# A new order for routing and loop entry in a mixture-of-experts layer

## The chip, the cores and the metric

One core of a Trainium2 chip runs the whole layer. The metric is the device time of one execution in microseconds, the median of three.

## What is computed

One encoder layer over 512 tokens of width 1024: a token mixer (a gated linear recurrence and differential attention, joined by gates and an output projection), a residual with two layer norms, then a mixture of experts. The change lies between the norm and the experts, so only that part is shown:

```python
def _moe(u, w_router, router_bias, we_gate, we_up, we_down, ws_gate, ws_up, ws_down):
    t = u.reshape(n, D)                                   # n = 512 tokens, D = 1024
    s = sigmoid(t @ w_router)                             # 64 experts
    sel = s + router_bias                                 # 8 groups of 8 experts
    grp_score = sum(top_k(groups of sel, 2))              # the 4 best groups stay
    sel = where(emask, sel, -inf); eidx = top_k(sel, 8)   # 8 experts for each token
    w = s[eidx] / sum(s[eidx]) * 2.5
    routed = sum over e of gate[:, e] * (silu(t @ we_gate[e]) * (t @ we_up[e])) @ we_down[e]
    shared = (silu(t @ ws_gate) * (t @ ws_up)) @ ws_down
    return routed + shared
```

## The kernel before

The kernel is one program with a hand-written instruction order for each engine; each engine takes its own queue in order, and semaphores join them. Tokens come in four tiles of 128.

Before the part in question the output projection (`project_out`, L1016) runs on TensorE, tile by tile, and VectorE adds the residual and makes two layer norms of each tile (`residual`, L1868 and L1871; `normed`, L1858 to L1862). The second norm writes `u_s`. GpSimd raises each variance to the power -1/2 (L717). TensorE transposes `u_s` (`transpose_u`, L1025), makes the router's logits (`route`, L1035) and the shared expert's gate/up product (`shared_up`, L1046), which is cut into 32 steps, eight for each tile, each step two matmul records of 512 columns. These steps fill TensorE's queue between the parts of the routing. ScalarE makes the scores (L1436), once three tiles' logits are there.

VectorE chooses the experts: token numbers and constant columns of a table (L1897 to L1912), group maxima (L1919), group ranks (L1921 to L1932), the eight best (L1934, L1935), `chosen` (L1936). Then come the weights (L1939 to L1942), their three bf16 parts in the table (L1944 to L1947), and a running count in the table's fourth column (L1950). TensorE sums `chosen` over tokens (`rank_tokens`, L1066 to L1069). From these sums VectorE makes a plan (L1956 to L2004) with two short returns to TensorE (`order_sums`, L1086 and L1089; `plan_row`, L1077 to L1080). The plan lists work items, each of two halves of up to 64 tokens of one expert, and the order in which the experts' weights are loaded. With the copy of the plan (L2004) the semaphore `route_ready` opens the loop on all engines.

There are 52 items here. For each one GpSimd copies the columns of the two experts (L769, L770), VectorE compares slot numbers (`pick_tokens`, L2012), TensorE picks tokens and weights (`pick_slots`, L1136), VectorE makes a row index (`token_index`, L2024) and weights (`token_weight`, L2034, L2036), GpSimd gathers the token rows by an indirect DMA (L749), TensorE transposes them (`transpose_rows`, L1145) and multiplies them by gate and up (`gate_up`, L1157), ScalarE and VectorE activate (L1484, L2057), TensorE transposes the result and projects it down (L1165, L1179), and GpSimd scatters it (L758). Each engine works some items ahead: picks three, indices and gathers two.

Weights come through a ring of four slots (`gu`, `down`). VectorE copies the first half of gate and up out of the ring (`take_gu`, L2049), ScalarE the second half (L1469) and the down projection (`take_down`, L1459); these copies free the slot (`gu_first`, `gu_second`, `down_taken`). SyncE issues the loads in order (`load_gu`, `load_down`). The first four loads need no plan, but the fourth waits for the end of the shared gate/up product, whose weights lie where its slot is.

Two of the four token tiles get their shared expert's output early: TensorE makes it (`shared_out`, L1127) from activations that VectorE made (`shared_acts`, L1892) and that TensorE and ScalarE transposed (`shared_transposed`, L1056; L1431), with `shared_early`, the shared down weights scaled by a gate vector (L1879). VectorE adds the output to `x1` (`shared_in_x1`, L2079). The semaphores between these two are quoted, since they tie two queues together:

```python
# TensorE, shared_out(t, half), t > 0
pe.wait_ge(x1_scaled, 2 * (t - 1) + half + 1)
# VectorE, shared_in_x1(t), for each half
dve.wait_ge(early_done, 2 * t + half + 1)
# VectorE, order at the loop's entry
take_gu(Item(0, 0, plan)); shared_in_x1(0); token_index(Item(0, 1, plan))
token_weight(Item(0, 1, plan)); pick_tokens(Item(0, 2, plan)); shared_in_x1(1)
# VectorE, then in item 0
token_index(item 2); pick_tokens(item 3); take_gu(item 1); activate(item 0); token_weight(item 2)
```

## Time and profile before

| | |
|---|---|
| median of three runs | 1331.9 us (1330.43 to 1335.65) |
| the profiled execution's own time | 1339.19 us |
| its span, first to last instruction | 1337.5 us |
| TensorE busy | 1273.0 us, 95% of the span |
| VectorE, ScalarE, GpSimd busy | 821.1, 705.3, 189.4 us |
| mean granted TensorE clock | 0.987 of full |
| DMA, mean over the span | 264 GB/s |

Times in the rows are microseconds from the first instruction, where not marked ns. PE is TensorE, DVE VectorE, ACT ScalarE, POOL GpSimd, SP SyncE; a q behind the name is the engine's queue. A row of an engine in time order merges instructions of one line that follow each other; in brackets stands how long the engine was idle before and what ended that. That name is inferred from semaphore events and can be one that only happened at the time. Register loads and branches do not count as busy.

### The profile page before, as it was taken

The numbers are of one execution on the slowest core, as the hardware profiler recorded it, in microseconds if no ns is written. First come the engines' busy times: TensorE is split into PE (matmuls) and PEld (weight loads), VectorE is DVE, ScalarE is ACT, GpSimd is POOL, SyncE is SP. The second block draws the span as 40 slices with busy tenths as digits, with TensorE's granted clock in tenths as the row PEclk, the third lists the DMA queues.
The fourth block names the chain that finished last, engine by engine and source line by source line (L and its number), as shares of the span: only waits on it lengthen the run. The fifth ranks groups of instructions, "written<-read, shape, count | busy, mean of one in ns | idle before, by whom it ended". The sixth has DMA issues, their size and how long they took to land.

```text
span 1337.5 us, 22107 instructions
## 1 busy us (share of the span) xinstructions
PE 1273.0 (95%) x6121; PEld 705.0 (53%) x6121; DVE 821.1 (61%) x1751; ACT 705.3 (53%) x938; POOL 189.4 (14%) x371
## 2 busy tenths in 40 slices
PE   2999999999999999999899999999899999989996
PEld 2778788877777787455333333333333333333332
DVE  6746778567888532687555555555455555545478
ACT  3346352334455321011577876777587777758711
POOL 1000000000011100221122221222121122212100
PEclk9899999999999999998999999999899999989999
DMA  8722446657932652443899999999999999999395
GB/s 319 236 63 95 149 135 220 220 203 210 277 100 63 217 192 78 166 166 134 268 331 369 354 380 376 380 377 374 374 381 373 377 376 373 390 382 372 105 386 234
DMA packets 138063, 353.65 MB, mean 264 GB/s; under 512 B 22526, under 2 KB 61559, under 8 KB 136994
## 3 DMA queue, kind: packets, MB, share of 16 engines
q1 hardware_dynamic: 119106, 303.05, 62.9%
q0 software_dynamic: 18912, 50.01, 10.5%
q8 instruction: 26, 0.43, 0.1%
q14 instruction: 19, 0.16, 0.0%
HBM read 326.08 MB, written 47.21 MB: 279 GB/s over the span
## 4 chain that ended last, share of the span: by engine, by line
PE 55%; DMA 33%; DVE 6%; SPq 3%; issue 2%; ACT 1%; POOL 0%; DVEq 0%; ACTq 0%; POOLq 0%
DMA gu<-in_we_up 28%; PE bank L859 10%; PE bank L861 9%; PE bank L860 9%; PE bank L1157 8%; PE bank L1016 4%; PE bank L1179 4%; DMA y_all<-y_rows 3%; SPq L610 2%; PE bank L925 2%; DVE acc_first L1578 1%; PE bank L949 1%; PE bank L1046 1%; PE bank L1145 1%; PE bank L936 1%
## 5 line engine op out<-in xcount | busy, mean ns | idle before, releaser
L1157 PE MATMUL bank<-gu_use,x_t 128*64 128x512 f32 x1664 | 370.2, 597 | 0.0
L1157 PEld LDWEIGHTS bank<-gu_use,x_t 128*64 128x64 f32 x1664 | 115.3, 137 | 218.1 <-issue 217.5
L1469 ACT ACTIVATE gu_use<-gu 128x1024 f32 x208 | 203.6, 1065 | 15.8 <-DMA gu<-in_we_up 15.8
L1459 ACT ACTIVATE down_use<-down 128x2048 f32 x103 | 191.6, 1921 | 0.0
L1179 PE MATMUL bank<-down_use,act_t 128*64 128x512 f32 x832 | 187.4, 592 | 0.0
L859 PE MATMUL bank<-h_hi,w_lo 128*128 128x512 f32 x448 | 184.7, 412 | 1.8 <-DVE h_lo L1600 1.0
L861 PE MATMUL bank<-h_hi,w_hi 128*128 128x512 f32 x448 | 176.2, 393 | 0.0
L860 PE MATMUL bank<-h_lo,w_hi 128*128 128x512 f32 x448 | 176.1, 393 | 0.0
L2049 DVE COPY gu_use<-gu 128x1024 f32 x208 | 130.4, 688 | 39.0 <-DMA gu<-in_we_up 19.8
L1595 DVE TENSOR_TENSOR w_lo<-stream,w_hi 128x1024 fp32r<-128x1024 f32 x72 | 88.0, 1222 | 101.6 <-ACT w_hi L1268 101.5
L2012 DVE TENSOR_TENSOR pick<-slot_id,places 128x512 bf16<-128x512 f32 x53 | 36.7, 693 | 146.8 <-POOL columns L770 146.7
L1179 PEld LDWEIGHTS bank<-down_use,act_t 128*64 128x64 f32 x832 | 59.6, 137 | 119.0 <-issue 119.0
L749 POOL DMA_INDIRECT x_rows<-u_rows,row_index x52 | 53.8, 1034 | 441.9 <-PE bank L1145 389.1
L859 PEld LDWEIGHTS bank<-h_hi,w_lo 128*128 128x128 f32 x448 | 85.0, 190 | 26.6 <-issue 7.6
L1484 ACT ACTIVATE silu<-bank 128x256 f32<-128x256 f32 x52 | 20.1, 387 | 145.4 <-PE bank L1157 145.4
L861 PEld LDWEIGHTS bank<-h_hi,w_hi 128*128 128x128 f32 x448 | 84.9, 190 | 18.8
L860 PEld LDWEIGHTS bank<-h_lo,w_hi 128*128 128x128 f32 x448 | 85.2, 190 | 17.4 <-issue 1.7
L1268 ACT ACTIVATE w_hi<-stream 128x1024 fp32r<-128x1024 f32 x72 | 75.9, 1054 | 30.3 <-PE bank L861 25.8
L2024 DVE TENSOR_SCALAR row_index<-bank 64x1 int32<-64x1 f32 x104 | 23.5, 226 | 83.7 <-PE bank L1136 81.5
L2072 DVE TENSOR_TENSOR y_item<-bank,g_row 128x512 f32<-128x512 f32 x104 | 66.9, 686 | 6.4 <-PE bank L1179 5.5
L1477 ACT ACTIVATE x_t<-bank 128x512 f32<-128x512 f32 x104 | 56.2, 597 | 4.9 <-PE bank L1145 4.9
L1145 PE MATMUL bank<-ident,x_rows 128*128 128x128 f32 x416 | 57.4, 283 | 0.0
(315 smaller groups left out, 1616.7 us busy)
## 6 DMA issues: line engine op xcount, KB each, us to landing
gu<-in_we_gate SPq DMA_DIRECT2D x128, 512.0 KB, 6.5
gu<-in_we_up SPq DMA_DIRECT2D x128, 512.0 KB, 8.8
down<-in_we_down SPq DMA_DIRECT2D x64, 1024.0 KB, 9.2
stream<-in_w_in SPq DMA_DIRECT2D x28, 1024.0 KB, 7.7
ada_w<-in_w_ada POOLq DMA_DIRECT2D x8, 2048.0 KB, 9.5
y_rows<-zeros SPq DMA_DIRECT2D x8, 2048.0 KB, 16.0
y_all<-y_rows SPq DMA_DIRECT2D x8, 2048.0 KB, 17.0
ada_first<-in_w_ada SPq DMA_DIRECT2D x16, 512.0 KB, 10.6
```

The source lines that it names most:

```text
L859: nc.tensor.matmul(o, w_lo[s][:, k, :], hi[:, k, :], start=(k == 0), stop=False)
L860: nc.tensor.matmul(o, w_hi[s][:, k, :], lo[:, k, :], start=False, stop=False)
L861: last = nc.tensor.matmul(o, w_hi[s][:, k, :], hi[:, k, :], start=False, stop=(k == KD - 1))
L1145: last = nc.tensor.transpose(bank[2 + k // 4][:, k % 4 * P:(k % 4 + 1) * P], x_rows[item.par][:, k * P:(k + 1) * P], ident[:, :])
L1157: last = nc.tensor.matmul(bank[item.par][rows, :], x_t[:, k, rows], gu_use[h][:, :, k, :], start=(k == 0), stop=(k == KD - 1))
L1179: last = nc.tensor.matmul(bank[5 + half][rows, :], act_t[:, f, rows], down_use[h][:, f, cols], start=(f == 0), stop=(f == FE - 1))
L1268: nc.scalar.activation(w_hi[n % 2][:, :, :], stream_of(group), ACT.Copy).then_inc(whi_ready, 1)
L1459: nc.scalar.activation(down_use[h][:, :, :], down[:, bass.ds(slot, 1), :, :].rearrange("p o k n -> p (o k) n"), ACT.Copy).then_inc(down_ta ...
L1469: last = nc.scalar.activation(gu_use[h][:, b, KD // 2:KD, :], gu[:, bass.ds(slot, 1), b, KD // 2:KD, :] .rearrange("p o k n -> p (o k) n") ...
L1595: V.tensor_tensor(w_lo[n % 2][:, :, :], stream_of(group), w_hi[n % 2][:, :, :].bitcast(F32), ALU.subtract).then_inc(wlo_ready, 1)
L2049: last = V.tensor_copy(gu_use[h][:, b, 0:KD // 2, :], gu[:, bass.ds(slot, 1), b, 0:KD // 2, :].rearrange("p o k n -> p (o k) n"))
L2072: last = V.tensor_tensor(y_item[item.par][:, cols], bank[5 + half][:, :], g2_row[:, cols], ALU.mult)
```

## The change

Nothing that is computed changes, only which engine does it and in which order.

- VectorE: the block of token numbers and constant columns (L1897 to L1912) runs ahead of the first residual; `branch` gets another place in memory for that.
- The product that scales `shared_early` goes from VectorE to GpSimd, behind the sixth of GpSimd's eight powers.
- The choice becomes a function, `choose`, which is called for three tiles and then for the fourth.
- The three bf16 parts of the weights become two copies on ScalarE and two subtractions on GpSimd, joined by semaphores.
- TensorE: `rank_tokens`, `order_sums` and `plan_row` have fewer shared steps between and before them; twelve steps instead of seven stand behind `plan_row`. The row transposes of item 0 stand ahead of all `shared_out`, and `shared_out(1, ...)` behind the gate/up product of item 0.
- ScalarE: the copies of the transposed shared activations come after its register loads for the plan. VectorE: two shared activations before the plan is copied; the index and weights of item 1 ahead of `take_gu(0)`.
- Registers are cleared before the wait for the plan, and GpSimd loads its ten in three lots.

```diff
-        branch = at("branch", 202, [P, T])
+        branch = at("branch", 198, [P, T])
         wo_w = [at("wo_w0", 142, [P, KD, 512]), at("wo_w1", 38, [P, KD, 512])]
...
         root_ready = sem("root_ready")
+        weight_ready, part_ready, rest_ready = lam_dot, lam_exp, zeros_ready
         out_ready = sem("out_ready")
...
-            def start(self, most=None):
+            def clear(self):
                 for registers in self.registers.values():
...
                         self.engine.reg_mov(register, 0)
+            def start(self, most=None):
                 self.load(0, range(max(self.first, 0), self.last + 1 if most is None else most))
...
-            def start_rest(self, least):
-                self.load(0, range(least, self.last + 1))
+            def start_rest(self, least, most=None):
+                self.load(0, range(least, self.last + 1 if most is None else most))
...
                 last_rstd(n)
+                if n == 2 * NT - 3:
+                    pool.wait_ge(early_in, 16)
+                    pool.wait_ge(vectors_in, 64)
+                    for f in range(FE):
+                        last = nc.gpsimd.tensor_tensor(shared_early[:, f, :], shared_early[:, f, :], g2_row[:, :], ALU.mult)
+                    last.then_inc(early_scaled, 1)
+            pool.wait_ge(part_ready, 2)
+            nc.gpsimd.tensor_tensor(rest[:, :, :], weight[:, :, :], table[:, :, :, 4], ALU.subtract).then_inc(rest_ready, 1)
+            pool.wait_ge(part_ready, 3)
+            pool.wait_ge(rest_ready, 2)
+            nc.gpsimd.tensor_tensor(table[:, :, :, 6], rest[:, :, :], table[:, :, :, 5], ALU.subtract).then_inc(rest_ready, 1)
+            pool.wait_ge(rest_ready, 3)
...
             pool.wait_ge(rows_cleared, 1)
+            plan = Plan(pool, (ITEM_E,), 0, 4)
+            plan.clear()
             pool.wait_ge(route_ready, 1)
-            plan = Plan(pool, (ITEM_E,), 0, 4)
             plan.start(2)
             expert_columns(Item(0, 0, plan))
-            plan.start_rest(2)
+            plan.start_rest(2, 4)
             expert_columns(Item(0, 1, plan))
             gather(Item(0, 0, plan))
+            plan.start_rest(4)
             gather(Item(0, 1, plan))
...
             route(3)
-            shared_up(1, range(1, KD))
+            shared_up(1, range(1, 6))
+            rank_tokens()
+            shared_up(1, range(6, KD))
             shared_up(2, range(0, 2))
-            rank_tokens()
-            shared_up(2, range(2, 7))
             order_sums()
-            shared_up(2, range(7, KD))
-            shared_up(3, range(0, 1))
+            shared_up(2, range(2, 4))
             plan_row()
-            shared_up(3, range(1, 5))
+            shared_up(2, range(4, KD))
...
                 wait(pe, actt_ready, item.n)
+                if isinstance(item.n, int) and item.n == 0:
+                    pe.wait_ge(sh_act_t, NT)
                 for f in range(FE):
...
             pick_slots(Item(0, 0, None))
-            for t in range(NT - 1):
+            for t in range(2):
                 shared_transposed(t)
-                shared_up(3, range(5 + t, 6 + t))
+                shared_up(3, range(2 * t, 2 * t + 2))
             pick_slots(Item(0, 1, None))
+            shared_transposed(2)
+            shared_up(3, range(4, KD))
+            transpose_rows(Item(0, 0, None))
+            shared_transposed(3)
             for half in range(2):
                 shared_out(0, half)
-            shared_transposed(3)
-            shared_out(1, 0)
-            transpose_rows(Item(0, 0, None))
-            shared_out(1, 1)
-            pe.wait_ge(sh_act_t, NT)
...
                 if first:
+                    for half in range(2):
+                        shared_out(1, half)
                     transpose_rows(item.ahead(1))
...
             score_out(NT - 1)
-            for t in range(NT - 1):
+            for t in range(2):
                 shared_silu_out(t)
-            for t in range(NT - 1):
-                shared_acted_out(t)
-            shared_silu_out(NT - 1)
+            act.wait_ge(weight_ready, 2)
+            nc.scalar.activation(table[:, :, :, 4], weight[:, :, :], ACT.Copy).then_inc(part_ready, 1)
+            act.wait_ge(rest_ready, 2)
+            nc.scalar.activation(table[:, :, :, 5], rest[:, :, :], ACT.Copy).then_inc(part_ready, 1)
+            shared_silu_out(2)
...
+            plan = Plan(act, (ITEM_L,), -1, 2)
+            plan.clear()
             act.wait_ge(route_ready, 1)
-            plan = Plan(act, (ITEM_L,), -1, 2)
             plan.start()
+            for t in range(NT - 1):
+                shared_acted_out(t)
+            shared_silu_out(NT - 1)
+            x_out(Item(0, 0, plan))
             shared_acted_out(NT - 1)
-            x_out(Item(0, 0, plan))
             act.wait_ge(sh_done, NT)
...
-            blocked = lambda row: row.rearrange("p (k q) -> p k q", k=KD)
-            for t in range(NT):
-                if t == NT - 1:
-                    dve.wait_ge(early_in, 16)
-                    for f in range(FE):
-                        last = V.tensor_tensor(shared_early[:, f, :], shared_early[:, f, :], g2_row[:, :], ALU.mult)
-                    last.then_inc(early_scaled, 1)
-                for half in range(2):
-                    residual(t, half)
-                link(normed(2 * t, x1[:, t, :], x1[:, t, :], ln1g_row[:, :], ln1b_row[:, :]))
-                normed(2 * t + 1, blocked(u_s[:, t, :]), by_feature(x1[:, t, :]), blocked(sc2_row[:, :]),
-                       blocked(sh2_row[:, :])).then_inc(u_ready, 1)
-            flat = lambda a: a[:, :, :].rearrange("p t e -> p (t e)")
-            def shared_acts(t):
-                dve.wait_ge(sh_silu, t + 1)
-                V.tensor_tensor(shared_acted[t][:, :], bank[SHARED_BANK[t]][:, DE:2 * DE], shared_silu[t][:, :], ALU.mult
-                                ).then_inc(sh_act, 1)
-            gs, rank, pen = (per_group[:, n, :, :] for n in range(3))
             dve.wait_ge(ids_ready, 2)
...
+            blocked = lambda row: row.rearrange("p (k q) -> p k q", k=KD)
             for t in range(NT):
-                dve.wait_ge(score_ready, t + 1)
-                link(V.tensor_tensor(select[:, t, :], score[:, t, :], route_bias[:, :], ALU.add))
-                for g in range(NG):
-                    last = V.max(top[:, t, g, :], select[:, t, g * EG:(g + 1) * EG])
-            link(last)
...
-                link(V.max(top_e[:, :], allowed[:, t, :]))
-                link(V.match_replace(struck[:, t, :], top_e[:, :], allowed[:, t, :], 2 * MASKED))
+                for half in range(2):
+                    residual(t, half)
+                link(normed(2 * t, x1[:, t, :], x1[:, t, :], ln1g_row[:, :], ln1b_row[:, :]))
+                normed(2 * t + 1, blocked(u_s[:, t, :]), by_feature(x1[:, t, :]), blocked(sc2_row[:, :]),
+                       blocked(sh2_row[:, :])).then_inc(u_ready, 1)
+            flat = lambda a: a[:, :, :].rearrange("p t e -> p (t e)")
+            def shared_acts(t):
+                dve.wait_ge(sh_silu, t + 1)
+                V.tensor_tensor(shared_acted[t][:, :], bank[SHARED_BANK[t]][:, DE:2 * DE], shared_silu[t][:, :], ALU.mult
+                                ).then_inc(sh_act, 1)
+            def choose(first, end):
+                tiles, count = slice(first, end), end - first
+                gs, rank, pen = (per_group[:, n, tiles, :] for n in range(3))
+                for t in range(first, end):
+                    dve.wait_ge(score_ready, t + 1)
+                    link(V.tensor_tensor(select[:, t, :], score[:, t, :], route_bias[:, :], ALU.add))
+                    for g in range(NG):
+                        last = V.max(top[:, t, g, :], select[:, t, g * EG:(g + 1) * EG])
+                link(last)
+                link(V.tensor_tensor(gs, top[:, tiles, :, 0], top[:, tiles, :, 1], ALU.add))
+                higher, same = above[:, tiles, :, :], equal[:, tiles, :, :]
+                other, own = bcast(gs, 2, NG), bcast(gs, 3, NG)
...
+                link(V.tensor_scalar(pen, rank, TOPG - 0.5, MASKED, ALU.is_gt, ALU.mult))
+                by_group = lambda a: a[:, tiles, :].rearrange("p t (g e) -> p (t g) e", e=EG)
+                spread_g = lambda a: bcast(a.rearrange("p t g -> p (t g)"), 2, EG)
+                link(V.tensor_tensor(by_group(allowed), by_group(select), spread_g(pen), ALU.add))
+                for t in range(first, end):
+                    link(V.max(top_e[:, :], allowed[:, t, :]))
+                    link(V.match_replace(struck[:, t, :], top_e[:, :], allowed[:, t, :], 2 * MASKED))
+            choose(0, NT - 1)
+            choose(NT - 1, NT)
             V.tensor_scalar(flat(chosen), flat(struck), 1.5 * MASKED, None, ALU.is_lt).then_inc(chosen_ready, 1)
...
             link(V.reciprocal(route_sum[:, 1, :], route_sum[:, 0, :]))
-            link(V.scalar_tensor_tensor(out=weight[:, :, :], in0=weight[:, :, :], scalar=ROUTED,
-                                        in1=bcast(route_sum[:, 1, :], 2, NE), op0=ALU.mult, op1=ALU.mult))
-            link(V.tensor_copy(table[:, :, :, 4], weight[:, :, :]))
-            link(V.tensor_tensor(rest[:, :, :], weight[:, :, :], table[:, :, :, 4], ALU.subtract))
-            link(V.tensor_copy(table[:, :, :, 5], rest[:, :, :]))
-            V.tensor_tensor(table[:, :, :, 6], rest[:, :, :], table[:, :, :, 5], ALU.subtract)
+            V.scalar_tensor_tensor(out=weight[:, :, :], in0=weight[:, :, :], scalar=ROUTED,
+                                   in1=bcast(route_sum[:, 1, :], 2, NE), op0=ALU.mult, op1=ALU.mult).then_inc(weight_ready, 1)
...
+            for t in range(2):
+                shared_acts(t)
             dve.wait_ge(item_row, 1)
...
-            for t in range(NT - 1):
-                shared_acts(t)
             plan = Plan(dve, (ITEM_L,), 0, 2)
+            plan.clear()
             pick_tokens(Item(0, 0, plan))
+            shared_acts(2)
+            plan.start()
             token_index(Item(0, 0, plan))
...
             pick_tokens(Item(0, 1, plan))
+            token_index(Item(0, 1, plan))
+            token_weight(Item(0, 1, plan))
             shared_acts(NT - 1)
-            plan.start()
             dve.wait_ge(sh_done, NT)
...
             shared_in_x1(0)
-            token_index(Item(0, 1, plan))
-            token_weight(Item(0, 1, plan))
             pick_tokens(Item(0, 2, plan))
```

## Rows read from the trace of the kernel before

**Rows 1.** Chain that ended last, in time order (start us, us, what), around 765 us.
```profile
765.02 1.81 ACT down_use L1459
...
772.66 9.39 DMA gu<-in_we_up
```

**Rows 2.** SyncE's waits from 640 to 765 us (us in total, times, longest).
```profile
SPq L618 <- ACT down_use L1459: 12.7, 4, 6.3
SPq L453 <- ACT gu_use L1469: 9.0, 3, 3.7
```

**Rows 3.** Engines' busy us by stretch; last three columns: granted clock, DMA share, GB/s.
```profile
620.00:622.00 2.00, 0.92 (x3) 0.09 (x1) 1.79 (x8) 0.00 (x0) 0.00 (x0) 1.00 0.00 0
626.00:628.00 2.00, 2.00 (x9) 1.08 (x7) 0.79 (x2) 0.00 (x0) 0.00 (x0) 0.50 0.00 0
...
690.00:765.00 75.00, 75.00 (x400) 29.35 (x398) 41.91 (x110) 58.06 (x66) 16.02 (x37) 1.00 0.97 350
```

**Rows 4.** VectorE in time order: start us, us, line, operation [idle before, releaser].
```profile
537.82 0.69 DVE L1868 SCALAR_TENSOR_TENSOR branch<-bank,g_row 128x512 f32<-128x512 f32 x1 [5.55 <-PE bank L1016]
...
583.67 2.35 DVE L1879 TENSOR_TENSOR shared_early<-shared_early,g_row 128x1024 f32<-128x1024 f32 x2
...
598.94 0.16 DVE L1897 CAST token_f<-token_id 128x4 f32<-128x4 int32 x1
...
602.59 0.23 DVE L1917 TENSOR_TENSOR select<-score,route_bias 128x64 f32<-128x64 f32 x1
...
606.01 0.23 DVE L1917 TENSOR_TENSOR select<-score,route_bias 128x64 f32<-128x64 f32 x1 [0.91 <-ACT score L1436]
...
607.20 0.42 DVE L1924 TENSOR_TENSOR above<-per_group 128x256 f32<-128x256 f32 x1
...
610.17 0.23 DVE L1934 MAX8 top_e<-allowed 128x8 f32<-128x64 f32 x1
...
612.50 0.29 DVE L1936 TENSOR_SCALAR chosen<-struck 128x256 f32<-128x256 f32 x1
...
614.41 0.67 DVE L1944 CAST table<-weight 128x256 bf16<-128x256 f32 x1
...
617.24 1.34 DVE L1950 TENSOR_TENSOR_SCAN table<-per_expert,token_y,chosen 128x64 bf16<-128x64 f32 x4
618.24 0.39 DVE L1956 TENSOR_SCALAR one_int<-bank 128x64 int32<-128x64 f32 x1
...
627.17 0.55 DVE L2004 CAST items<-bank 1x384 int32<-1x384 f32 x1 [1.49 <-PE bank L1080]
...
648.38 0.46 DVE L2024 TENSOR_SCALAR row_index<-bank 64x1 int32<-64x1 f32 x2
```

**Rows 5.** TensorE in time order, same columns.
```profile
605.56 7.94 PE L1046 MATMUL bank<-shared_gu,u_t 128*128 128x512 f32 x18
...
616.41 4.51 PE L1046 MATMUL bank<-shared_gu,u_t 128*128 128x512 f32 x10
...
627.00 5.71 PE L1046 MATMUL bank<-shared_gu,u_t 128*128 128x512 f32 x8
...
647.43 7.09 PE L1157 MATMUL bank<-gu_use,x_t 128*64 128x512 f32 x32
...
657.80 7.09 PE L1157 MATMUL bank<-gu_use,x_t 128*64 128x512 f32 x32
...
1195.25 8.27 PE L1157 MATMUL bank<-gu_use,x_t 128*64 128x512 f32 x32
```

**Rows 6.** GpSimd in time order; the second follows eight register loads.
```profile
590.64 1.51 POOL L717 TENSOR_TENSOR rstd<-rstd,minus_half 128x1 f32<-128x1 f32 x1 [8.27 <-DVE rstd L1858]
...
632.57 0.19 POOL L769 COPY places<-place 128x4 f32 x1 [2.95 <-issue]
```

**Rows 7.** GpSimd by line and shape: busy us, mean ns, idle before.
```profile
L709 POOL TENSOR_TENSOR square<-yb 128x512 f32<-128x512 f32 x8 | 8.3, 1041 | 100.3 <-DVE yb L1810 100.3
```

**Rows 8.** The first gather of token rows, issued at 634.2 us: issue to landing.
```profile
DMA to landing us min/median/max: 4.8/4.8/4.8
```

17 lines of the change are left out of this document (5 added, 12 removed).

## The prediction, made before the result was known

> **What bounds the kernel now.** I read four views. First the chain that ended last: from the front to the expert loop it runs through TensorE, at 765 us it still goes through an engine (ScalarE's copy of a down projection, which frees a ring slot), and only then turns into back to back weight transfers [rows 1]. Second, SyncE's waits: from 640 to 765 us it waits 12.7 and 9.0 us for ring slots that ScalarE frees, 21.7 us in seven waits [rows 2]; the DMA engines are 0.97 busy in the last 75 us of that [rows 3]. So the transfers of the loop's first ten items are released by the items, and what shifts these items shifts the DMA stream behind them. Third, the engines in time order between 598 and 658 us: the plan is out (`route_ready`) at 627.17 + 0.55 = 627.72 us [rows 4], the first item's gate/up product starts at 647.43 and the second's at 657.80, 10.37 us apart [rows 5]. Fourth, the clock: TensorE is busy only 0.92 of 2 us at 620 and is then granted 0.50, its 1.2 GHz level, at 626 [rows 3]. The change has to be judged at the second item, because from there on the order of the loop is the same in both kernels.
>
> **Part 1: up to the chosen experts.** The block that makes token numbers and the constant columns takes 602.59 - 598.94 = 3.65 us on VectorE. It moves to where VectorE idles 5.55 us for the first output projection [rows 4]; its inputs come from GpSimd right after the last input projection, so I cost it at nothing there. Were that cover gone it would delay the first tile by at most 3.65 us, and TensorE, not VectorE, paces that stretch. The scaling of `shared_early`, 2.35 us of VectorE [rows 4], goes to GpSimd. I cost it by the nearest row, 1.04 us for 128x512 [rows 7], so 4 x 1.04 = 4.2 us for 2 x 128x1024. It fits ahead of the seventh rstd power, before which GpSimd idles 8.27 us [rows 6]. Bounds: nothing, and 4.2 us if it were not covered. VectorE gains nothing from it, for the last tile's choice waits for ScalarE's score until 606.01 us [rows 4] and that follows TensorE's queue, which is unchanged.
>
> A rule weighed here, which the sum does not need: the Trainium skill (GPSIMD Engine Reference, Specifications) says GpSimd shares its SBUF interfaces with VectorE and contends with VectorE instructions that have two SBUF inputs, and these run beside the moved product. The row above shows 1.04 us each, and no run of this case yet shows the product beside them. By the rule the 4.2 us would stretch, towards the 8.27 us of cover; the last normalisation would be late only beyond that.
>
> With that block gone, three tiles choose in the wait for the last score: 598.9 to 606 us holds it (3.4 us of group maxima from 602.59, then the common part below). What is left after 606.01 was 612.79 - 606.01 = 6.78 us for four tiles. For one tile, six operations on 64 instead of 256 elements cost 0.23 instead of 0.42 (-1.1), and three top-eight searches fewer cost (612.50 - 610.17)/4 = 0.58 each (-1.75): 3.9 us, so the choice is out at 609.9, 2.9 us earlier [rows 4].
>
> **Part 2: choice to plan.** The three weight parts leave VectorE: 617.24 - 614.41 = 2.83 us [rows 4]. They become two copies on ScalarE and two subtractions on GpSimd, about 0.5 us each by the row of 1.04 us for 512 elements [rows 7] with semaphores between, done near 618; the table is wanted only after the plan, near 623. Bounds: 0 to 1 us. What remains is 1.6 us to the weights and 1.0 us of scans, so VectorE could read the ranks at 612.6. TensorE reaches the rank sums five shared steps (10 matmuls of 7.94/18 = 0.44 us) after 605.56, at 609.9, and they end 616.41 - 612.79 = 3.6 us after the choice at most, 613.2 [rows 5]. So the read at 618.24 comes at 613.2: 5.0 us gained. The plan arithmetic is the same. TensorE's queue ahead of the plan row is shorter (two steps) and at full clock, so some of the 1.49 us that VectorE waited for that row [rows 4] goes too; two shared products (0.8) come in there. `route_ready` at 621.9, 5.8 us earlier.
>
> **Part 3: plan to the first item.** Twelve shared steps now stand behind the plan instead of seven: (12-7) x 0.88 = 4.4 us back onto TensorE, against the half-rate stretch that before paid here (eight matmuls in 5.71 instead of 3.5 us [rows 5]). One register load costs 2.95/8 = 0.37 us [rows 6], and ScalarE's six, 2.2 us, now stand ahead of its copies of the shared activations, so TensorE waits some 1.2 us for the bank of the first. Written out from a plan row ending at 620.8: four shared steps, 624.3; the first pick, a transpose, two steps and the wait, 628; two steps, the second pick, a transpose and the last four steps, 633.7. The gather, issued near 628.8 after VectorE's register loads, lands 4.8 us later [rows 8], 633.6, just in time for the row transposes. Then the last shared transpose and the first tile's shared product (8 matmuls, 3.5 us): 638.4. VectorE adds it to x1 (0.7), picks for item 2 (0.7), and the gate/up product starts at 640.2 instead of 647.43: 7.2 us gained [rows 5].
>
> **Part 4: first item to second, where it is lost.** The second tile's shared product (3.5 us) now follows the first gate/up product on TensorE. But VectorE's `shared_in_x1(1)`, which waits for it, still stands ahead of everything VectorE does in item 0: the indices of item 2, the picks of item 3, `take_gu(1)`, the activation, the weights of item 2. Before, that queue opened at 648.38, 0.95 us after the first gate/up start, and the second gate/up started 657.80 - 648.38 = 9.42 us after its opening [rows 4, 5]. Now it opens 7.1 (gate/up) + 3.5 (shared product) + 0.7 (x1) = 11.3 us after the start, at 651.5. Behind it stand GpSimd's gather and columns, then TensorE's transposes. 640.2 + 11.3 + 9.4 = 660.9, against 657.80: 3.1 us lost. TensorE also stands nearly idle for some 7 us before it, and the row at 1195.25, after a similar gap, shows such a product at 8.27 instead of 7.09 us [rows 5]: 1.2 us more. Bounds of this last term: 0 and 7.1 us (the whole product at half rate). I take 1.2.
>
> **Sum.** 3.1 + 1.2 = 4.3 us later at the end of the second product, and by [rows 1, 2] that carries to the end. The profiled execution took 1339.19 us (span 1337.5, 1.7 around it), so 1343.5 for it; its time stands 7.3 us above the median 1331.9, which becomes 1336.2.
>
> **Rivals.** (a) The early start counts and the late second item does not: transfers of loads 3 and 4 are issued about 2.5 us earlier, since the shared products end at 633.7, and the ring of four hides the late item. The end then moves with the DMA stream: 1331.9 - 2.5 = 1329.4. For it: DMA 0.97 busy [rows 3]. Against it: 21.7 us of slot waits [rows 2]. It decides if no transfer waits for a slot between the second item and 765 us. (b) VectorE's queue runs through faster than the 9.42 us of before, since the waits in it for GpSimd's gather and columns shrink by 3 us, and TensorE does not stand idle long enough to lose the clock: 1331.9, no change. For it, that these waits are on another engine with little else to do; against it, that each waits for an index that VectorE makes in the same queue. (c) The clock falls in the entry, with its gaps and tiny matmuls, as it did at 626 [rows 3]: there the rows pay 5.71 - 3.5 = 2.2 for eight matmuls and about 1 more around them, so 3.2 on top: 1339.4. The Trainium skill (TensorE: Matmul & The Clock Gate, Part 1) says activity releases the full clock and idleness takes it back, on a phase the program does not set; by it this can fall either way. (d) The change does little: if the choice still had to wait for all of VectorE's queue, the route would come only 2.8 us earlier (the parts) and the first item 4.2, so the second would be 6.1 late and the end 1339.2.
>
> **Chances and range.** Forecast 0.45, (a) 0.15, (b) 0.15, (c) 0.17, (d) 0.08. With a spread of 2.5 us either side, as the three runs have, 1328.5 to 1342 leaves out no more than 2 in 10; the forecast's own range is 1333 to 1340. A measurement tells about 0.5% (6.7 us) from no change. Faster by over that needs all 5.8 us of the earlier plan and more, 0.06; slower by over that is (c), (d) and the forecast's upper bound, 0.20; within it 0.74.
>
> **What would show it.** Right: the chosen experts at about 610 us, `route_ready` near 622, first gate/up near 640, then 20 us and not 10 to the second, with VectorE waiting for the shared product in x1 and TensorE for VectorE's activation or picks; slot waits up to 765 us as before. Wrong: VectorE's index of item 2 before the end of the first gate/up product; a second gate/up before 657; a stream whose slot waits are gone, so that the end follows the transfers; or a granted clock near 0.5 after 622.

## The result, and the profile after

The changed kernel took 1341.9 us (median of 6 runs, 1340.1 to 1344.0) beside 1333.0 us for the kernel before on the same chips (6 runs, 1328.1 to 1335.7): ratio 1.0068, interval 1.0041 to 1.0095. The ratios here and below belong to their intervals and are not exact quotients of the two medians; where the two tell different things both are given. That is 5.5 to 12.7 us slower, where 4.3 us had been forecast with a time of 1336.2; the time lies at the upper end of the range, and "slower by over 0.5%" had been given 0.20. The profiled execution took 1340.19 us, its span 1338.1 us.

All the work up to here ran some 2 us earlier in this execution than in the one shown of before, already long ahead of the changed part, so positions are compared from one row that the change leaves alone: the start of the last router logits on TensorE, 601.68 us after and 603.72 us before. The first fence is TensorE in time order in the changed kernel.

```profile
601.68 2.00 PE L1052 MATMUL bank<-w_route,u_t 128*128 128x64 f32 x16 [0.31 <-ACT u_t L1436]
...
608.96 0.43 PE L1084 MATMUL bank<-chosen,upper 128*128 128x64 f32 x2 [0.93 <-DVE chosen L1962]
...
640.53 7.09 PE L1173 MATMUL bank<-gu_use,x_t 128*64 128x512 f32 x32
647.55 3.70 PE L1143 MATMUL bank<-shared_early,shared_act_t 128*128 128x512 f32 x8
...
658.97 0.69 PE L1183 MATMUL bank<-ident,acted 128*128 128x128 f32 x2 [6.84 <-DVE acted L2081]
...
662.03 8.15 PE L1173 MATMUL bank<-gu_use,x_t 128*64 128x512 f32 x32
674.93 7.09 PE L1173 MATMUL bank<-gu_use,x_t 128*64 128x512 f32 x32
```

Against [rows 5]: the first gate/up product starts 38.85 us after the logits instead of 43.71, so 4.86 us were gained. The second starts 21.50 us after the first instead of 10.37, and the third 12.90 after that instead of 11.83: from 4.86 us ahead the kernel falls to 6.27 and then 7.34 us behind. TensorE waited 6.84 us for VectorE's activation. The same stretch on VectorE:

```profile
649.57 0.69 DVE L2103 SCALAR_TENSOR_TENSOR x<-x,bank 128x512 f32<-128x512 f32 x1 [9.02 <-PE bank L1143]
...
651.89 0.46 DVE L2048 TENSOR_SCALAR row_index<-bank 64x1 int32<-64x1 f32 x2
654.83 0.69 DVE L2036 TENSOR_TENSOR pick<-slot_id,places 128x512 bf16<-128x512 f32 x1 [2.48 <-POOL columns L785]
...
655.89 2.50 DVE L2073 COPY gu_use<-gu 128x1024 f32 x4
658.42 0.48 DVE L2081 SCALAR_TENSOR_TENSOR acted<-bank,picked,silu 128x256 f32<-128x256 f32 x1
```

VectorE stood for 9.02 us, during the whole first product, at `shared_in_x1(1)`, and the copy `take_gu(1)`, which frees a ring slot, came at 655.89 instead of 652.38. What SyncE and the transfers made of it, first its waits from 640 to 765 us (us in total, times, longest), then the engines in two stretches with the columns of [rows 3]:

```profile
SPq L621 <- ACT down_use L1480: 17.7, 4, 8.0
SPq L610 <- DVE gu_use L2073: 16.5, 4, 9.4
```

```profile
645.00:655.00 10.00, 7.13 (x30) 2.97 (x26) 1.90 (x5) 3.22 (x5) 1.62 (x5) 1.00 0.48 173
655.00:665.00 10.00, 5.65 (x24) 3.03 (x26) 6.04 (x16) 6.00 (x6) 1.62 (x5) 0.66 0.70 213
```

The same stretches of the kernel before:

```profile
645.00:655.00 10.00, 10.00 (x52) 4.11 (x51) 6.01 (x13) 5.25 (x7) 2.78 (x10) 1.00 0.82 285
655.00:665.00 10.00, 9.37 (x53) 4.06 (x53) 5.27 (x14) 8.80 (x10) 1.63 (x5) 1.00 0.78 277
```

One wait for VectorE's copy lasted 9.4 us (4.4 before), the DMA engines fell to 0.48 busy where they had been at 0.82, and the clock to 0.66. The slot waits did not go away, as rival (a) wanted; SyncE's waits for slots that ScalarE and VectorE free grew from 28.8 us to 37.2 (before, 7.1 us for VectorE's copies come to the 21.7 of [rows 2]). At 690 to 765 us the DMA share is 0.96 beside 0.97 [rows 3].

How long the shift lasts can be read from TensorE. The 14th gate/up product, the first row after and the second before:

```profile
805.09 7.09 PE L1173 MATMUL bank<-gu_use,x_t 128*64 128x512 f32 x32
```

```profile
799.80 7.09 PE L1157 MATMUL bank<-gu_use,x_t 128*64 128x512 f32 x32
```

Against the logits it is 7.33 us late, as the third was (7.34): between the third and the 14th product lie 130.16 us after and 130.17 before, and TensorE is busy for all of the 100 us from 700 to 800.

The routing gained less than forecast. VectorE and then GpSimd in time order:

```profile
580.43 3.30 DVE L1887 SCALAR_TENSOR_TENSOR u_s<-u_s,rstd,sh_row 128x1024 f32<-128x1024 f32 x1 [0.45 <-POOL rstd L720]
...
584.36 2.13 DVE L1896 SCALAR_TENSOR_TENSOR x<-x,branch 128x512 f32<-128x512 f32 x1
...
605.13 0.22 DVE L1940 TENSOR_TENSOR select<-score,route_bias 128x64 f32<-128x64 f32 x1
...
608.61 0.29 DVE L1962 TENSOR_SCALAR chosen<-struck 128x256 f32<-128x256 f32 x1
...
612.34 0.22 DVE L1978 TENSOR_SCALAR one_int<-bank 128x64 int32<-128x64 f32 x1 [0.71 <-PE bank L1086]
...
617.88 0.78 DVE L2014 SCALAR_TENSOR_TENSOR plan_cols<-plan_cols 64x1 f32<-64x1 f32 x1
...
620.12 1.16 DVE L2023 TENSOR_SCALAR place<-place 128x256 f32<-128x256 f32 x1
...
621.99 0.54 DVE L2028 CAST items<-bank 1x384 int32<-1x384 f32 x1
```

```profile
580.30 5.63 POOL L741 TENSOR_TENSOR shared_early<-shared_early,g_row 128x1024 f32<-128x1024 f32 x2
589.77 1.51 POOL L720 TENSOR_TENSOR rstd<-rstd,minus_half 128x1 f32<-128x1 f32 x1 [3.83 <-DVE rstd L1883]
...
617.78 1.23 POOL L747 TENSOR_TENSOR table<-rest,table 128x256 bf16<-128x256 f32 x1 [1.31 <-ACT table L1468]
619.30 1.84 POOL L792 MEMSET x_rows<- 128x1024 f32 x2 [0.28 <-POOL table L747]
```

From the logits' start, `chosen` is out 1.85 us earlier (7.22 instead of 9.07), the ranks are read 3.86 us earlier (10.66 instead of 14.52) and the plan's copy ends 3.15 us earlier (20.85 instead of 24.00). Four of VectorE's rows are far longer than in the kernel before, and each overlaps a row of GpSimd: 3.30 us instead of 1.28 and 2.13 instead of 0.69 beside the moved product, 0.78 instead of 0.15 beside the second subtraction of the weight parts, 1.16 instead of 0.29 beside the clearing. And the last tile's select, at 605.13, has no idle time ahead of it, where before VectorE waited 0.91 us for the score [rows 4].

### The profile page after: what moved, and what is told of

The parts are those of the page before. It is cut to its first block, busy times and chain, and to the rows that moved or that the text cites. A ratio compares the mean times of both kernels' runs of the same rounds, so it can differ in the third digit from the quotient of the medians.

```text
span 1338.1 us, 22119 instructions
## 1 busy us (share of the span) xinstructions
PE 1272.3 (95%) x6121; PEld 701.9 (52%) x6121; DVE 822.5 (61%) x1753; ACT 706.9 (53%) x940; POOL 196.5 (15%) x375
## 4 chain that ended last, share of the span: by engine, by line
DMA 29%; PE 17%; SPq 2%; issue 1%; DVE 1%; ACT 0%; DVEq 0%; POOL 0%; ACTq 0%
DMA gu<-in_we_up 28%; PE bank L1173 8%; PE bank L1197 4%; SPq L613 2%; PE bank L1249 1%; DMA y_all<-y_rows 1%; PE bank L1161 1%; PE bank L1257 1%; PE bank L1243 1%; PE bank L1183 0%; SPq L487 0%; DVE gu_use L2073 0%; ACT down_use L1480 0%; DVE x L2237 0%; PE bank L1152 0%
```

## The experiments

All the kernels below were timed beside the kernel before, whose medians there were 1333.1 to 1334.8 us. The table at the end of this section has all results.

**1 and 2. The late addition, undone in two ways.** One moves VectorE's addition, the other the products that it waits for.

```diff
# e1_x1_later, VectorE
 pick_tokens(Item(0, 2, plan))
-shared_in_x1(1)
...
     if not end:
         token_weight(item.ahead(2))
+    if isinstance(item.n, int) and item.n == 0:
+        shared_in_x1(1)
# e2_shared_first, TensorE: shared_out(1, half) behind shared_out(0, half), not behind gate_up
```

> The changed kernel, with one edit: VectorE adds the second tile's shared output to x1 at the end of its work for item 0 instead of ahead of it. Queue theory (VectorE's queue, blocked behind the late shared product, makes the second item late, and that lateness is carried to the end): the second gate/up product starts about 14 us after the first instead of 21.5, TensorE keeps its full clock there, and the time falls by some 8.5 us from the changed kernel's 1341.9, to about 1333.5. Rival (the slowdown comes from elsewhere, and the weight stream hides the late item): the interval shortens all the same, and the time stays at about 1342.

> The changed kernel, with the second tile's shared product back ahead of the first gate/up product on TensorE, VectorE as changed. Queue theory: first gate/up 3.5 to 4 us later, second 10.4 us after it, so the second item stands about 7 us sooner than in the changed kernel and at full clock: about 1334. Rival (the slowdown comes from elsewhere): about 1342.

e1_x1_later took 1334.8 us (ratio 0.9993, 0.9964 to 1.0021), e2_shared_first 1336.1 (1.0021, 0.9993 to 1.0049): either edit takes back the whole loss within the interval. VectorE in e1_x1_later, in time order:

```profile
641.99 0.47 DVE L2048 TENSOR_SCALAR row_index<-bank 64x1 int32<-64x1 f32 x2 [0.36 <-PE bank L1152]
644.93 0.69 DVE L2036 TENSOR_TENSOR pick<-slot_id,places 128x512 bf16<-128x512 f32 x1 [2.48 <-POOL columns L785]
...
645.99 2.50 DVE L2073 COPY gu_use<-gu 128x1024 f32 x4
649.16 0.48 DVE L2081 SCALAR_TENSOR_TENSOR acted<-bank,picked,silu 128x256 f32<-128x256 f32 x1 [0.67 <-ACT silu L1505]
```

The index, the picks and the copy now run under the first product (641.61 to 648.70), the activation follows it at once, and the second product starts at 655.46: 13.85 us, where 14 had been expected; 3.5 of them are the shared product. What the first item had gained was not seen at the end in either.

**3. The late addition alone, in the kernel before.**

```diff
# e3_before_shared_late, TensorE
 shared_transposed(3)
-shared_out(1, 0)
 transpose_rows(Item(0, 0, None))
-shared_out(1, 1)
...
 gate_up(item)
 if first:
+    for half in range(2):
+        shared_out(1, half)
     transpose_rows(item.ahead(1))
```

> The kernel before, with one part of the change alone: the second tile's shared product stands behind the first gate/up product on TensorE. Queue theory: the first gate/up starts up to 3.5 us sooner, the second 21.5 us after it instead of 10.4, and with a product at a lower clock the time rises by 6 to 9 us, to about 1341 (before about 1333). Rival (the stream hides it): within 1 us of before.

1347.6 us (6 runs, 1343.5 to 1356.9), ratio 1.0132 (1.0097 to 1.0168): 17.6 us slower by the ratio (12.9 to 22.4) and 13.6 by the medians, by either more than the 6 to 9 us expected. TensorE in it, in time order:

```profile
642.58 1.54 PE L1145 MATMUL bank<-ident,x_rows 128*128 128x128 f32 x8 [4.31 <-DMA x_rows<-u_rows,row_index]
...
645.30 9.35 PE L1157 MATMUL bank<-gu_use,x_t 128*64 128x512 f32 x32 [0.81 <-ACT x_t L1477]
654.58 3.70 PE L1127 MATMUL bank<-shared_early,shared_act_t 128*128 128x512 f32 x8
...
665.99 0.69 PE L1165 MATMUL bank<-ident,acted 128*128 128x128 f32 x2 [6.83 <-DVE acted L2057]
...
669.06 7.72 PE L1157 MATMUL bank<-gu_use,x_t 128*64 128x512 f32 x32
```

The edit also uncovered the first gather: TensorE had half of the shared product (1.96 us) and a wait of 1.87 us for VectorE ahead of the row transposes, and now stands 4.31 us, after which the first gate/up product takes 9.35 instead of 7.09 us. That lengthens the wait of VectorE, the second product comes 23.76 us after the first, and the third 13.0 us later against the logits than in the kernel before. So the expectation lacked two things, the gather's cover and a fall of the clock in the first product, not only in the second; the 13.0 us are close to the 13.6 of the medians and lie within the interval of the ratio.

**4 and 5. GpSimd's clearing ahead of the weight parts.** The lines that clear the two row buffers move from behind the weight parts to ahead of them, so that the clearing no longer runs beside the end of the plan.

```diff
+pool.wait_ge(rows_stored, 16 * NT); pool.wait_ge(rows_zeroed, 16 * 2 * NT); pool.wait_ge(u_tr, NT)
+for par in range(2):
+    last = nc.gpsimd.memset(x_rows[par][:, :], 0.0)
+last.then_inc(rows_cleared, 1)
 pool.wait_ge(part_ready, 2)
...
 pool.wait_ge(rows_cleared, 1)
```

> As the first kernel of this set, with GpSimd's two memsets of the gathered rows ahead of its two subtractions for the weight parts, where they stood before. Contention theory (GpSimd's memset holds up VectorE's scaling of place, 1.16 us in the changed kernel, 0.29 before): that instruction falls back to about 0.3 us, the plan is out about 0.9 us sooner, and the time is 0 to 1 us below the first kernel of this set. Rival (the 1.16 us has another cause): the instruction stays at 1.16 us and the time is that of the first.

> The changed kernel with one edit alone: GpSimd clears the two row buffers ahead of the weight parts; VectorE's order stays. Theory 1 (the late second item is all that costs): the stretched VectorE instructions of the plan (1.16 instead of 0.29 and 0.78 instead of 0.15 us) shrink by up to 1.5 us, the first and the second gate/up product start up to 1.5 us earlier, still 21.5 us apart, and the time is 1340.4 to 1341.9 us. Theory 2 (the plan's stretch on VectorE costs more than its own length, as the 5 us between e4_x1_later_memset_early and e1_x1_later would say): 1337 us. Rival: the difference between those two was scatter, and this one lies at 1342.

On top of e1_x1_later it gave 1329.9 us (0.9977, 0.9957 to 0.9997), alone in the changed kernel 1342.7 (1.0055, 1.0027 to 1.0083): against their own bases 5 us in one and nothing in the other. `place` took its 0.29 us again in both:

```profile
623.46 0.29 DVE L2023 TENSOR_SCALAR place<-place 128x256 f32<-128x256 f32 x1
```

But the plan did not come 0.9 us sooner in these two profiled executions. After the logits its copy ended at 22.44 us (e4, where e1_x1_later has 20.46) and 22.37 us (e5, where the changed kernel has 20.85), and e5's products came 1.5 us later, not earlier; they were 21.51 us apart, as expected. TensorE in e4:

```profile
609.84 0.44 PE L1084 MATMUL bank<-chosen,upper 128*128 128x64 f32 x2 [0.94 <-DVE chosen L1962]
...
612.25 1.91 PE L1086 MATMUL bank<-chosen,ones 128*128 128x64 f32 x8
```

The clock fell under the rank sums (0.50 of full from 612 to 616 us): their last group takes 1.91 us instead of the 1.06 of a full clock, VectorE waits 1.70 us for it and later 1.51 us for the order sums. What the early clearing gives at a full clock is seen in experiments 11 and 12.

**6. Clearing early and the shared product ahead.**

> The changed kernel with two edits: the second tile's shared product back ahead of the first gate/up product on TensorE, and GpSimd's clearing ahead of the weight parts. Theory 1: 10.4 us between the first two gate/up products, all up to 1.5 us earlier than in e2_shared_first, 1334.6 to 1336.1 us. Theory 2 (an early clearing gives 5 us): 1331. If what is gained ahead of the second item is carried one for one, as what is lost is, the third gate/up product, 3 us earlier against the router's last logits than in the kernel before, gives 3 to 4.5 us: 1329.5 to 1331.

1330.7 us (0.9973, 0.9947 to 0.9999), first and second product 10.38 us apart.

**7. The addition in the middle.** To see which of the work behind it counts, it stands behind item 2's index and item 3's picks, ahead of the copy and the activation.

```diff
 if not end:
     pick_tokens(item.ahead(3))
+if isinstance(item.n, int) and item.n == 0:
+    shared_in_x1(1)
 if not last:
     take_gu(item.ahead(1))
```

> The changed kernel with VectorE's addition of the second tile's shared output moved behind the index of item 2 and the picks of item 3, still ahead of the copy out of the ring and the activation. Theory 1 (two chains hang on that queue, and the longer after the shared output is copy, activation, transposes): from the end of the addition, 11.5 us after the first product's start, 2.5 us for the copy, 0.55 for the activation and 3.1 us of transposes follow, so the second product starts 17.6 us after the first instead of 21.5, and the time is about 1338. Rival: only the index and the picks behind it matter, since the gather hangs on them; then 14 us, as in e1_x1_later, and 1335.

1340.9 us (1.0037, 1.0008 to 1.0066). TensorE in it:

```profile
640.78 7.09 PE L1173 MATMUL bank<-gu_use,x_t 128*64 128x512 f32 x32
...
655.08 0.44 PE L1183 MATMUL bank<-ident,acted 128*128 128x128 f32 x2 [2.71 <-DVE acted L2081]
...
657.49 8.52 PE L1173 MATMUL bank<-gu_use,x_t 128*64 128x512 f32 x32
```

16.71 us between the products: of the 7.65 us between the changed kernel (21.50) and e1_x1_later (13.85), 4.79 go with the index and picks and the gather's columns behind them, 2.86 with the copy and the activation. The clock falls here too, with a wait of TensorE of only 2.71 us, and costs 1.43 us in the second product.

**8. The weight parts back on VectorE**, in the kernel of experiment 4 (the five lines as they stood before; ScalarE's and GpSimd's parts taken out).

> The kernel of e4_x1_later_memset_early with the three weight parts back on VectorE, 2.83 us of it ahead of the running count. Theory 1 (what the earlier plan gives is carried to the end): VectorE's rank read comes up to 2.8 us later, less the 0.7 to 1.5 us that it waited for the ranks or for the order sums, so the plan and the first two gate/up products are 1.3 to 2.8 us late and the time is 1331 to 1333 us. Rival (an earlier plan is not carried to the end, since the weights' transfers for the first items are released by other work): the products are late by as much and the time stays at 1330.

1335.5 us (0.9997, 0.9968 to 1.0026). The products came 0.85 us later against the logits than in e4's profiled execution, not 1.3 to 2.8: that one had the fallen clock and VectorE's waits of 1.70 and 1.51 us, and this one waits 1.00 us in all. Beside the same kernel at full clock there (e12 below) they come 3.26 us later and the plan 2.47 us, part of it by a fall of the clock at 620 us, ahead of the plan row. So two profiled executions of one kernel put the price of the parts at 0.85 us and at 3.26 us, on either side of the expected 1.3 to 2.8. With no subtraction on GpSimd, VectorE's 64x1 instruction took 0.14 us.

**9 and 10. Two more on the kernel of experiment 6**: the addition moved to the end of item 0 as well, and the choice of all four tiles together.

```diff
# e10_choose_together
-choose(0, NT - 1)
-choose(NT - 1, NT)
+choose(0, NT)
```

> The kernel of e6_first_memset_early, and VectorE's addition of the second tile's shared output at the end of item 0. Theory: in e6_first_memset_early that addition waits for nothing any more, so moving it takes 1.4 us out of VectorE's queue ahead of the second item and no wait; the second gate/up product already starts 10.4 us after the first, the least that TensorE's own work allows, so nothing changes: 1330.7 us within 2. Rival (VectorE's queue still sets the copies out of the ring, and these the transfers): 1.4 us faster, 1329.

> The kernel of e6_first_memset_early with the choice of all four tiles together again, after the last score; this undoes the part of the change in which three tiles choose ahead. From the row of the router's last logits the choice was out after 7.2 us with three ahead and 9.1 us in the kernel before, so it comes 1.9 us later. Theory 1 (the plan follows the choice): `route_ready` and the first three gate/up products 1.5 to 1.9 us later, the time 1332 to 1333. Theory 2 (in e6_first_memset_early VectorE waited 1.4 us for the rank sums, at half clock, and this wait takes it up): products at most 0.5 us later and 1330.7 us. If the time changes by 4 us or more, the times of these kernels do not follow the entry's shifts of 1 or 2 us, and the 5 us between e1_x1_later and e4_x1_later_memset_early cannot be read from the entry either.

e9 took 1331.4 us (0.9980, 0.9956 to 1.0004), with the products where they were, as the theory said. e10 took 1338.6 (1.0020, 0.9991 to 1.0048), 8 us above e6, more than either theory allowed. TensorE and VectorE in e10:

```profile
613.14 0.43 PE L1084 MATMUL bank<-chosen,upper 128*128 128x64 f32 x2 [2.78 <-DVE chosen L1960]
...
616.92 1.92 PE L1086 MATMUL bank<-chosen,ones 128*128 128x64 f32 x8
```

```profile
618.87 0.23 DVE L1976 TENSOR_SCALAR one_int<-bank 128x64 int32<-128x64 f32 x1 [3.07 <-PE bank L1086]
```

A later choice lengthens TensorE's wait from 0.94 to 2.78 us, the rank sums take 5.70 us (4.06 in e6, where the clock falls later under them, and 3.34 in the changed kernel), and the plan and all three products come 3.5 us later than in e6: 1.8 from the choice and the rest from the clock. That the longer wait made the clock fall is not shown: it fell in e4 and e6 after 0.94 us. The entry explains 3.5 of the 8 us, and the two were not timed together.

**11 and 12. The same two kernels again.** Experiment 4 was 5 us faster than experiment 1, while its profiled execution has the third product 1.4 us later, so both were repeated.

> The kernel of e1_x1_later, unchanged, beside that of e4_x1_later_memset_early. If the 5 us between the two belong to the kernels, this one takes 1334 to 1336 us again and the other 1329 to 1331. If they are the scatter of a median of twelve, the two come within 2 us of each other, near 1332.

> The kernel of e4_x1_later_memset_early, unchanged, for the same question: 1329 to 1331 us and 4 us or more below the other if the difference belongs to the kernels, within 2 us of it if it is scatter.

1331.9 us (1.0008, 0.9975 to 1.0042) and 1333.4 us (0.9992, 0.9962 to 1.0023): the order is reversed. The 5 us were scatter, and with them falls the finding that experiment 4 beats the kernel before. The medians of the two kernels moved by 2.9 and 3.6 us between the two times. In these two profiled executions the clock stayed full from the choice to the plan, and e12's plan is 0.85 us ahead of e11's (20.02 and 20.87 us after the logits), as expected of the early clearing.

**13. The scaling product back on VectorE**, the one part of the change that had been costed at nothing and never tried.

```diff
# e13_product_on_vector: L741 leaves GpSimd; VectorE, ahead of the last tile's residual:
+if t == NT - 1:
+    dve.wait_ge(early_in, 16)
+    for f in range(FE):
+        last = V.tensor_tensor(shared_early[:, f, :], shared_early[:, f, :], g2_row[:, :], ALU.mult)
+    last.then_inc(early_scaled, 1)
```

> The changed kernel with the product that scales `shared_early` back on VectorE, where it stood before. In the changed kernel two VectorE instructions beside GpSimd's product took 3.30 and 2.13 us, in the kernel before 1.29 and 0.69, together 3.45 us, more than the 2.35 us that VectorE was relieved of; VectorE's last norm ends 1.16 us nearer to the last router logits than before. Theory (the two engines slow each other, and this is what the choice is short of): both instructions take 1.29 and 0.69 again, VectorE reaches the choice 1.1 us earlier, it ends for three tiles at about the time of the last score, and `chosen` is out 6.1 instead of 7.2 us after the start of the last logits; the plan comes up to 1.1 us earlier and the time is 1340.8 to 1341.9 us. Rival (the two instructions waited for something else): they keep their length and VectorE is 2.35 us later still.

1342.6 us (10 runs; 1.0052, 1.0022 to 1.0083), with the late addition still in it. VectorE in it:

```profile
583.13 1.28 DVE L1881 SCALAR_TENSOR_TENSOR u_s<-u_s,rstd,sh_row 128x1024 f32<-128x1024 f32 x1 [0.45 <-POOL rstd L720]
...
587.32 0.69 DVE L1890 SCALAR_TENSOR_TENSOR x<-x,branch 128x512 f32<-128x512 f32 x1
...
606.75 0.23 DVE L1939 TENSOR_TENSOR select<-score,route_bias 128x64 f32<-128x64 f32 x1
...
610.24 0.29 DVE L1961 TENSOR_SCALAR chosen<-struck 128x256 f32<-128x256 f32 x1
```

With the logits at 604.39, `chosen` is out after 6.14 us (6.1 expected, 7.22 in the changed kernel), and the plan's copy ends after 19.77 instead of 20.85. The rival fell: both rows have their length of before.

**14 to 16. All of it together.** e14 is e6 with the product on VectorE, e15 adds the late addition, e16 is e14's kernel again.

> The kernel of e6_first_memset_early with the same edit: no GpSimd product beside VectorE, the clearing early, the shared product ahead of the first gate/up product. Theory: `chosen` 1.1 us earlier against the last logits, and if the clock does not fall there the plan 1 us earlier too; the third gate/up product 61.5 us after the logits instead of 62.5, 1329.7 to 1330.7 us. That would be 4.4 us ahead of the kernel before at the third item; if the time is then not below 1331, an early entry is not carried to the end.

> The kernel of e14_first_early_vector, and the addition at the end of item 0. In e14 the second product started 11.03 us after the first and not 10.38, for TensorE waited 0.63 us for VectorE's weights and 0.60 for the gather of rows, both behind the addition. Theory: these waits go, 10.4 us apart, the third product 61.0 us after the logits instead of 61.65, the time 0.7 us under that of e14_again. Rival (the waits have another cause): nothing changes.

> The kernel of e14_first_early_vector, unchanged. If an early entry is carried to the end, as a late one is, it is again 4 us or more below the kernel before, ratio 0.994 to 0.997. If e14's result was scatter, as that of e4_x1_later_memset_early was, the interval of the ratio takes in 1.

e14 took 1328.1 us (11 runs; 0.9939, 0.9914 to 0.9965), e16 1330.7 (0.9981, 0.9957 to 1.0006), e15 1327.3 (0.9951, 0.9925 to 0.9977). The 11.03 us of e14 were one execution's gather: e16, the same kernel, shows 10.38, and e15 10.37, so there was nothing for e15's edit to take away; the wait of 0.63 us for VectorE's weights stands in all three. TensorE in e15:

```profile
642.64 7.09 PE L1167 MATMUL bank<-gu_use,x_t 128*64 128x512 f32 x32
...
653.01 7.09 PE L1167 MATMUL bank<-gu_use,x_t 128*64 128x512 f32 x32
```

All kernels; the positions are starts of the first three gate/up products after the start of the last router logits in the profiled execution, and the last column but one is the median less that of the kernel before timed beside it, all in us:

| kernel | 1st | 2nd | 3rd | 3rd against before | median | median against before | ratio |
|---|---|---|---|---|---|---|---|
| before | 43.71 | 54.08 | 65.91 | | 1333.0 | | 1 |
| changed | 38.85 | 60.35 | 73.25 | +7.3 | 1341.9 | +8.9 | 1.0068 |
| e13 changed, product on VectorE | 37.79 | 59.28 | 72.24 | +6.3 | 1342.6 | +7.8 | 1.0052 |
| e5 changed, cleared early | 40.39 | 61.90 | 74.81 | +8.9 | 1342.7 | +8.2 | 1.0055 |
| e3 before, product late | 42.66 | 66.42 | 78.89 | +13.0 | 1347.6 | +13.6 | 1.0132 |
| e7 addition in the middle | 38.87 | 55.58 | 68.84 | +2.9 | 1340.9 | +6.4 | 1.0037 |
| e8 as e4, parts on VectorE | 41.29 | 55.14 | 66.97 | +1.1 | 1335.5 | +1.0 | 0.9997 |
| e4 as e1, cleared early | 40.44 | 54.29 | 66.13 | +0.2 | 1329.9 | -4.2 | 0.9977 |
| e12 as e4 | 38.03 | 51.88 | 63.71 | -2.2 | 1333.4 | 0.0 | 0.9992 |
| e10 as e6, four tiles together | 43.83 | 54.20 | 66.03 | +0.1 | 1338.6 | +5.5 | 1.0020 |
| e1 addition late | 39.05 | 52.90 | 64.73 | -1.2 | 1334.8 | +0.8 | 0.9993 |
| e11 as e1 | 38.88 | 52.73 | 64.56 | -1.3 | 1331.9 | -1.6 | 1.0008 |
| e2 product first | 40.75 | 51.13 | 62.96 | -2.9 | 1336.1 | +2.1 | 1.0021 |
| e6 as e2, cleared early | 40.33 | 50.71 | 62.54 | -3.4 | 1330.7 | -3.8 | 0.9973 |
| e9 as e6, addition late | 40.32 | 50.69 | 62.52 | -3.4 | 1331.4 | -1.7 | 0.9980 |
| e14 as e6, product on VectorE | 38.79 | 49.82 | 61.65 | -4.3 | 1328.1 | -6.7 | 0.9939 |
| e16 as e14 | 38.80 | 49.18 | 61.01 | -4.9 | 1330.7 | -3.6 | 0.9981 |
| e15 as e14, addition late | 38.80 | 49.17 | 61.01 | -4.9 | 1327.3 | -7.0 | 0.9951 |

## Why the prediction was wrong

**The mechanism held.** A shared product behind the first gate/up product and its addition ahead of VectorE's loop queue make the second item late, and that costs more than the earlier plan gives. e1 and e2 show it, each undoing one side of the tie, and e3 shows that it needs nothing else of the change. The interval between the products was forecast at 20.7 us and measured at 21.50; the queue's opening at 11.3 us after the first start and measured at 11.36 (651.89 - 640.53); the slower second product at 1.2 us and measured at 1.06. The 0.8 us that the interval is longer lie behind the opening (10.14 us instead of 9.42): there the second item's row transposes took 1.94 us instead of 1.06 while the clock was down, so the gap cost TensorE some 1.9 us and not 1.2.

**The step that failed is the size of Part 2**, "`route_ready` at 621.9, 5.8 us earlier". The times 621.9 for `route_ready` and 640.2 for the first product look as if they had come out (the copy starts at 621.99 and ends at 622.53, the product at 640.53), but only by the luck that the whole execution ran 2.04 us earlier; the gain at the plan was 3.15 us. Step by step:

- The step in Part 1 "VectorE gains nothing from it", the scaling product on GpSimd at nothing for VectorE. It is not nothing but a loss: VectorE was relieved of 2.35 us and lost 2.02 + 1.44 = 3.46 us in two instructions beside the product. It reached the choice 1.1 us later, was still choosing for three tiles at 605.13 when the last score had been ready since 603.94, and the choice gained 1.85 instead of 2.9 us. e13 gives back 1.08 us at the plan.
- The two GpSimd instructions beside the plan, GpSimd's clearing and the second subtraction, were not in the sum. The clearing costs 0.87 us of VectorE's path (e13's plan after 19.77 us, e14's after 18.90, the only difference up to there being the clearing), the subtraction 0.63 (0.78 beside it, 0.15 before and 0.14 in e8, which has no subtraction on GpSimd).

1.08 + 0.87 + 0.63 = 2.58 of the 2.65 us missing. All three are one error. The prediction weighed the rule that GpSimd and VectorE contend, but only for what it does to GpSimd's instruction, "towards the 8.27 us of cover"; that came out (5.63 us instead of 4.2, and 3.83 us of the cover left). What it does to VectorE's, on the path, was left out.

**Part 3** gave 4.86 us where 7.2 had been forecast; from the plan on it was right (1.7 us more than Part 2 instead of 1.4). **Part 4** lost 11.13 us where 10.33 had been forecast. **The sum** from these is 11.13 - 4.86 + 1.06 = 7.3 us at the third item instead of 4.3. Measured at the end: 8.9 us, interval 5.5 to 12.7.

**That it carries to the end** held for losses. The five kernels with the third product 2.9 to 13.0 us late are 6.4 to 13.6 us slower by their medians and 4.9 to 17.6 by their ratios, all with intervals above 1. In four of them the transfers are thinner between 645 and 665 us than in the kernel before, though not in e7 (DMA share 0.68 and 0.94 in its two halves, 0.82 and 0.78 before): in e3, from 655 to 665 us, the DMA share is 0.08.

```profile
655.00:665.00 10.00, 4.16 (x16) 2.08 (x14) 4.73 (x10) 4.95 (x7) 1.63 (x5) 0.93 0.08 27
```

For gains it holds by and large. The five runs 3.4 to 4.9 us ahead at the third item have medians 1.7 to 7.0 us below that of the kernel before timed beside them, and the intervals of three of them, e14, e15 and (by a hair) e6, are wholly below 1; that of e16, e14's kernel again, reaches 1.0006. Those 1.2 to 2.9 us ahead, e1, e11, e12 and e2, cannot be told from it. A median of one kernel moves by 2.6 to 3.6 us from one time to another, which is as large as the shifts, and over all kernels the median's difference lies between 4.4 us below (e4) and 5.4 us above (e10) what the third product says. By its ratio e10 is 2.7 us slower, with an interval that reaches below 1; whether it lost more than its entry shows stays open.

The traces say where the shift is kept and where the scatter comes in. From the third to the 14th gate/up product all 18 profiled executions take 130.16 or 130.17 us, whatever their shift; from the 14th to the last they take 456.0 to 469.2 us, the two of one kernel up to 6.3 us apart, with waits of TensorE near 812, 948 and 1192 us in the kernel before (1.67, 4.67 and 4.62 us). So the shift is carried whole to about 800 us, and one pair of executions says nothing on the end: of the 7.3 us by which the changed kernel is late, 0.6 are left at the last product, beside an execution of the kernel before that stood 6.2 us above its median. Behind the 14th product the five late executions take 460.2 us on the mean and the other thirteen 464.1, so part of a loss may be made up there; the medians do not show it.

**The rivals.** (a) fell: slot waits grew. (b) fell: the waits in the queue behind the opening were the same, 2.48 us for GpSimd's columns. (d), which had been given 0.08, has the numbers nearest to the measured ones: the plan 2.8 us earlier (3.15 measured), the first item 4.2 (4.86), the second 6.1 late (6.27), and 7.3 us at the end, as much as the third product is late. Its condition held in part: the last tile's choice did wait for VectorE's queue (no idle time ahead of 605.13), but three tiles were chosen ahead, the parts gave 2.0 us at the rank read where 2.1 had been forecast, and the rest was lost to the rows beside GpSimd. (c), a fall of the clock between choice and plan, did not happen in the changed kernel's profiled execution, and did in others: the two rows are e1_x1_later and the same kernel again.

```profile
612.00:616.00 4.00, 4.00 (x14) 2.55 (x14) 2.62 (x15) 0.00 (x0) 0.00 (x0) 0.57 0.62 187
```

```profile
612.00:616.00 4.00, 4.00 (x31) 3.52 (x32) 3.09 (x12) 0.00 (x0) 0.00 (x0) 1.00 0.60 246
```

The same kernel is granted 0.57 in one execution and 1.00 in the other, as the Trainium skill (TensorE: Matmul & The Clock Gate, Part 1) says of a phase that the program does not set. For e4's kernel the two profiled executions differ so, and the third product lies 2.4 us apart between them, where (c) had put 3.2. Eleven executions have TensorE idle for 0.92 to 0.96 us ahead of the rank sums; under them the clock fell in five (e1, e4, e5, e6, e9) and not in six. It fell in e10, after 2.78 us, and in none of the six that have no idle time there (before, e3, e13 to e16).

## What to carry to other kernels

When work is moved behind a long product on one engine, look for the instruction on another engine that waits for it, and count everything queued behind that instruction: here two additions of 0.7 us held back an index, a gather, a copy that frees a ring slot and an activation. Move the waiting instruction in the same edit. And when work goes to GpSimd, price what runs on VectorE at the same time, not GpSimd alone: the version that leaves the product on VectorE, clears early and keeps the shared product ahead (e14, e15) has the lowest medians, 6.7 and 7.0 us below the kernel before, and 3.6 us when it was repeated (e16).
